# Which buffers the ring tiles in `hbt` name as written and read

### What does this kernel compute?

```python
def step(S, blk):                     # retention, per chunk
    qc, kc, vc = blk
    s = jnp.einsum('bihd,bjhd->bhij', qc, kc) * inner[None]
    o = (jnp.einsum('bhij,bjhe->bihe', s, vc)
         + jnp.einsum('bihd,bhde->bihe', qc, S) * q_dec[None, :, :, None])
    S = (S * chunk_dec[None, :, None, None]
         + jnp.einsum('bjhd,bjhe->bhde', kc * k_dec[None, :, :, None], vc))
    return S, o
...
# cross-attention into 256 memory tokens; mem_k and mem_v of the samples are inputs
s = jnp.einsum('blhd,bmhd->bhlm', qm, mem_k.astype(jnp.float32)) * (MEM_HEAD_DIM ** -0.5)
p = jax.nn.softmax(s, axis=-1)
om = jnp.einsum('bhlm,bmhd->blhd', p, mem_v.astype(jnp.float32))
```

### What was edited?

Two places that named the whole list `B_hb` now name its first two entries. What is computed, the instructions and their order in each engine stay as they are.

```diff
@@ -734,7 +734,7 @@
         for i in range(4):
             _v, _b = arH.view(i * 2048, 2048)
             kvf.append(_v); B_kvr.append(_b)
-        kvf.append(hbt[:]); B_kvr.append(B_hb)
+        kvf.append(hbt[:]); B_kvr.append(B_hb[:2])
         kvf.append(stgt[:].bitcast(BF16)); B_kvr.append(B_stg)
@@ -1010,7 +1010,7 @@
         tf_n[0] = NTF
-        B_pr = [[B_gaux], B_x[1], B_stg, B_hb]
+        B_pr = [[B_gaux], B_x[1], B_stg, B_hb[:2]]
         pr = [gaux[:], xbuf[1][:], stgt[:], hbt[:].bitcast(F32)]
```

### Where does the old version spend its time?

One profiled execution on the slowest core, in us unless ns is written; L12 is line 12 of the kernel. 1 busy time (PEld: TensorE's weight loads), 2 busy tenths in 40 slices (PEclk: granted clock), 3 DMA queues, 4 the chain that ended last, 5 costly groups with the idle time before them and its releaser, 6 DMA issues.

```text
span 1455.5 us, 22955 instructions; the slowest of 8 cores (1444.5 to 1455.5 us)
## 1 busy us (share of the span) xinstructions
PE 1199.1 (82%) x7652; PEld 660.0 (45%) x7652; DVE 583.4 (40%) x1057; ACT 457.5 (31%) x946; POOL 334.8 (23%) x425
## 2 busy tenths in 40 slices
PE   3679988999999788899999675783867568899984
PEld 1334433455545344444456454452645446444431
DVE  3444433442222445552135352642635254322355
ACT  3332222222223334442223241432324143422232
POOL 2322212221000101113334232331423233233200
PEclk9989999999999899999999796986989798999998
DMA  9414211114666666734112352316125231611064
GB/s 228 124 31 84 47 29 30 30 30 65 106 100 109 114 113 122 122 70 115 30 30 67 108 135 85 112 70 183 49 98 135 85 120 56 181 30 30 30 229 161
DMA packets 38003, 134.36 MB, mean 92 GB/s; under 512 B 4864, under 2 KB 8960, under 8 KB 33024
## 3 DMA queue, kind: packets, MB, share of 16 engines
q0 software_dynamic: 10224, 56.66, 23.0%
q1 hardware_dynamic: 27664, 76.23, 15.9%
HBM read 160.56 MB, written 28.98 MB: 130 GB/s over the span
## 4 chain that ended last, share of the span: by engine, by line
PE 66%; DMA 11%; DVE 8%; issue 6%; ACT 5%; POOL 2%; SPq 1%; DVEq 0%; ACTq 0%; POOLq 0%
PE psf L418 64%; DMA hbt<-sret 3%; DMA pms<-c_maskX 2%; DMA arF<-c_cos 2%; PE psh L421 2%; DMA hbt<-cmv 2%; ACT arH L1143 1%; DMA mgd<-xp 1%; DVE arH L1268 1%; DVE arF L1425 1%; DMA hbt<-cmk 1%; ACT arH L1431 1%; DVE arF L1282 1%; POOL ob L684 1%; ACT mgd L478 1%
## 5 line engine op out<-in xcount | busy, mean ns | idle before, releaser
L418 PE MATMUL psf<-hT,w 128*128 128x512 bf16 (+1 forms) x3456 | 697.3, 356 | 6.7 <-DVE tf L1086 2.5
L418 PEld LDWEIGHTS psf<-hT,w 128*128 128x128 bf16 x3456 | 317.6, 100 | 342.7 <-issue 33.7
L418 PE MATMUL psf<-ob,w 128*128 128x512 bf16 (+1 forms) x960 | 196.1, 347 | 0.0
L418 PE MATMUL psf<-arH 128*128 128x256 bf16 (+1 forms) x232 | 46.0, 297 | 122.9 <-DMA hbt<-sret 117.3
L418 PE MATMUL psf<-w,hT 128*128 128x256 bf16 x1120 | 130.3, 275 | 2.0 <-DVE arH L1321 1.7
L418 PEld LDWEIGHTS psf<-ob,w 128*128 128x128 bf16 x960 | 86.9, 98 | 90.6
L550 ACT ACTIVATE tf<-psf,hbg 128x512 f32<-128x512 f32 (+1 forms) x95 | 60.2, 633 | 204.9 <-PE psf L418 200.9
L561 DVE SCALAR_TENSOR_TENSOR tf<-tf,psf 128x512 f32<-128x512 f32 (+1 forms) x79 | 47.9, 607 | 175.1 <-PE psf L418 165.4
L418 PEld LDWEIGHTS psf<-w,hT 128*128 128x128 bf16 x1120 | 109.5, 99 | 18.5 <-issue 2.5
L565 POOL TENSOR_TENSOR mgd<-tf,mgd 128x512 bf16<-128x512 f32 (+1 forms) x79 | 78.8, 1005 | 157.7 <-DVE tf L561 157.7
L1086 DVE TENSOR_TENSOR tf<-psf,arF 128x512 f32<-128x512 f32 (+1 forms) x160 | 96.6, 610 | 43.4 <-PE psf L418 20.4
(11 more groups left out here) (176 smaller groups left out, 1257.2 us busy)
## 6 DMA issues: line engine op xcount, KB each, us to landing
w<-wb POOLq DMA_DIRECT2D x38, 1024.0 KB, 10.7
mgd<-xp SPq DMA_DIRECT2D x16, 512.0 KB, 10.0
arH<-cmk POOLq DMA_DIRECT2D x12, 512.0 KB, 15.8
arH<-cmv POOLq DMA_DIRECT2D x10, 512.0 KB, 7.1
arF<-xp SPq DMA_DIRECT2D x10, 512.0 KB, 5.1
yp<-arF SPq DMA_DIRECT2D x10, 512.0 KB, 2.9
gaux<-sret SPq DMA_DIRECT2D x8, 512.0 KB, 4.9
xbuf<-sret SPq DMA_DIRECT2D x8, 512.0 KB, 5.3
```

The costliest lines, as they stand in the source:

```text
L418: P.op('pe', lambda e: e.matmul(out, lhsT=lhsT, rhs=rhs, start=start, stop=stop), reads=reads, writes=[wbuf])
```

### What were the times without the change?

| | us |
|---|---|
| time, median of 3 runs | 1459.93 |
| time of the profiled execution | 1457.12 |
| span of its slowest core | 1455.5 |
| spans of the 8 cores | 1444.5 to 1455.5 |
| PE (TensorE matmul) busy | 1199.1 (82%) |
| DVE (VectorE) busy | 583.4 (40%) |
| ACT (ScalarE) busy | 457.5 (31%) |
| POOL (GpSimd) busy | 334.8 (23%) |

### Faster or slower?

Change in run time: -10.0%.

The changed kernel takes 1316.86 us (median of 10 runs; the kernel before, beside it, 1460.73 us, median of 10). The ratio is 0.9003 with a 95% interval of 0.8989 to 0.9018, so about 144 us are gone.

A forecast was written before the change was run, and what follows sets the result against it. TensorE was taken to bound the stages around the change, losing only waits. Gains of 116 + 11 + 20 = 147 us, less 10 us coming back, gave 1459.9 - 137 = 1323 us, range 1303 to 1350.

The forecast's parts named there:

- false waits in retention: Retention: seven matmul waits on the state load into `hbt`, 117.3 us, shrink to 1.4 us of true waits; 116 us go.
- the clock behind them: Retention, after each of seven stalls: TensorE runs at a lower clock, costing 2.9 us each; 20 us go.
- false waits in the memory stage: Memory stage: two TensorE waits on K/V loads into `hbt`, 6.6 and 4.6 us, disappear; 11 us go.
- 10 us that should come back: Allowance: exposed table load at head changes (12.11 us), less time between steps for stores, cos/sin and state loads; 10 us.
- The rival: Retention: sync queue paces it, waits return one step later at state copies, more transfer collisions; 1465 us; slower given 0.01.

### Why was the prediction right?

The forecast was 1323 us; 1316.9 us were measured. It was the kernel before less four terms: false waits in retention (116 us), the clock behind them (20), false waits in the memory stage (11), and 10 us that should come back. Direction and cause held, and so did the two large terms. Two steps missed: retention had eight false waits and not seven, and the term of the memory stage was sized on one core. They err in opposite directions, so that the total is nearer than its steps.

- **The main cause: a false wait of TensorE in retention.** The forecast read the 117.3 us that PE waited for loads into `hbt` as a matter of bookkeeping: the matmuls do not read `hbt`, but a list of buffers shared with half of the arena made the load their last writer. It counted on 116 us. PE's idle time in retention fell by 115.0 us on the same core, and with the list shortened for the state ring alone the kernel took 1326.3 us against 1462.2. That the load is what costs was shown by leaving the long list in the in-place update only: this took 1347.0 us in the profiled execution, with eight waits of about 3 us. With the first quarter of the arena still named, and the second quarter (running state and masked scores) not, it took 1318.0 us and had no stall, so the second quarter it was.
- **The clock behind each stall.** The forecast took 2.9 us, read behind one stall, for each of seven restarts, 20 us. Over 15 us behind each of the seven the granted mean was 0.74 to 0.87, a loss of 2.0 to 3.9 us each and 20.0 us in all. PE's busy time in retention fell by 18.9 us at unchanged work, while the granted clock there rose from 0.88 to 0.99. In the kernel before, PE stood idle for 13 to 22.5 us before each of these stretches and then ran partly at 1.2 GHz. By the Trainium skill, page "TensorE: Matmul & The Clock Gate", section "Loop structure matters more than you think", a loop that waits for a DMA before its matmuls lets the array's clock drop to half. This trace agrees: behind a stall of 13 us the granted clock was 0.50 for 4 us, 0.53 in the next 2 us and 1.00 in the 2 us after, a mean of 0.81 over 15.3 us.
- **The memory stage.** The forecast took the two waits on K/V loads, 6.6 and 4.6 us on the slowest core, as 11 us. On that core the stage became 10.8 us shorter. In the time of the kernel it is less: with the K/V list alone shortened, 1454.8 us against 1462.2, which is 7.4 us, with an interval from 3.5 to 9. The eight cores had lost between 3 and 12 us in this stage (287.6 to 296.0 us before, 284 to 285 us with the list shortened), 8.1 us in the mean, and retention was 3.0 us longer in the mean with it (one execution each).
- **The wait that the forecast left out.** In the last odd step no state is left to load, and in the kernel before PE waited 3.2 us for the update of `hbt` instead; the granted mean was 0.89 over the 15 us behind it, a loss of 1.6 us. This wait is gone too, so about 5 us more stood to be gained in retention than the 116 + 20 = 136 us of the forecast.
- **The 10 us that should come back.** On the slowest core of before, retention became 133.8 us shorter where these terms make 141, so about 7 us came back. Some 4 of them are new waits: the false waits that went add up to 120.5 us and PE's idle time fell by 115.0, of which the forecast had counted 1.4. The table load at a change of head still takes 12.38 us and the transfers behind it still queue up. VectorE waits 4.7 us for the sample mask in two steps and GpSimd 6.3 us for the decay table in three, which neither did before; of this TensorE sees 1.5 us, and ACT's casts hold PE for 5.8 us in all, against 5.2 us before. The rival, that the sync queue paces retention and the wait would turn up a step later at the copies of the states, would have given 1465 us; it fell, since no copy waited for a state load in the changed kernel.

For the kernel as a whole the four gains make 116 + 20 + 5 + 11 = 152 us and 144 were measured, so about 8 us came back of the 10 allowed. That the forecast's own sum without the allowance, 147 us, lies near 144 is luck: the wait left out hides most of what came back. With the state ring alone the kernel gained 135.9 of 141 us; the K/V ring added 8.0 us to that, of 11.

### What carries over to other kernels?

When an engine waits for a transfer into a tile that its instruction does not read, the wait comes from the dependency lists, and the cure is a name and not a schedule. A list that is extended for one stage (`B_hb.append(...)`) and passed on whole in a later one is the typical source; look for tiles whose buffer list covers more than the tile. What a false name costs depends on what is recorded right behind it: here naming all 4096 columns cost 136 us and naming the first half of them nothing.

When waits are summed, count every one of a kind, also where it shows under another releaser (here the update instead of the load). Add for each the stretch at the lower clock behind it, and size a term on several cores before calling it the kernel's.

### What did the runs show of the hardware?

Behind a stall of 13 us TensorE's clock stood at its lower level for about 6 us and then rose. In the kernel before, core 1, PE waited 12.95 us for a load until 950.72 us; its windows behind that (PE busy is the first number behind the comma, the granted clock the third from the end):

```profile
950.70:952.70 2.00, 1.98 (x10) 1.42 (x11) 0.00 (x0) 0.24 (x1) 0.00 (x0) 0.50 0.00 0
952.70:954.70 2.00, 2.00 (x9) 1.07 (x8) 0.00 (x0) 1.73 (x8) 0.00 (x0) 0.50 0.04 8
954.70:956.70 2.00, 2.00 (x7) 0.67 (x5) 0.17 (x1) 0.46 (x2) 1.02 (x1) 0.53 0.00 0
956.70:958.70 2.00, 2.00 (x12) 0.92 (x11) 1.35 (x2) 0.00 (x0) 0.00 (x0) 1.00 0.00 0
```

TensorE's clock fell across waits of 3 us. In the kernel in which only the update names the long list, the granted clock was 1.00 over the 12.9 us ahead of one such wait and 0.86 over the 12.0 us behind it. The first matmul after 2.99 us of idle time still took 0.27 us; two overlapping ones then took 0.42 us, and the next two 0.63 us, which is the pace at 1.2 GHz, half of 2.4 (two such matmuls take 0.38 us at the full clock, and 0.63 us in the kernel before behind its long stalls). On another core the first one already took 0.36 or 0.37 us in five of eight cases. The loss was 1.7 us behind this wait of 3 us; behind the stalls of 13 to 22.5 us in the kernel before it was 2.0 to 3.9 us, and it did not follow their length (2.9 us behind the longest). So short waits are not free: against the changed kernel these eight cost 10.4 us in busy time beside 18.6 us more idle time.

A small transfer at a change of head, the decay mask of 128 KB (128 x 256 f32), took 12.11 us before and 12.38 us after. Two weight blocks of 1 MB are being loaded at about that time; that these cause it was not tried.
